# A mixture-of-experts trunk step on one core: fourteen weight slots and 32 units of experts in place of six slots and 38 units

## The chip, the cores and the metric

The kernel runs on one NeuronCore of a Trainium2 chip. The metric is the device time of one execution in microseconds (us). The profiler numbers the engines' work as PE (TensorE matmul), PEld (TensorE weight load), DVE (VectorE), ACT (ScalarE), POOL (GpSimd) and SP (SyncE, which only issues transfers here). All data is float32.

## What is computed

One step of a two-layer trunk over 384 tokens (128 context, 256 latent) of width 1024. Each layer has a mixer and then a mixture of experts with 64 small experts; a router sends every token to six of them. Cut to what the change touches:

```python
def moe(x, router_w, router_bias, w_gate, w_up, w_down, s_gate, s_up, s_down):
    ...
    _, idx = lax.top_k(masked, TOP_K)              # TOP_K = 6 of N_EXPERTS = 64
    wts = jnp.take_along_axis(scores, idx, axis=1)
    wts = wts / (jnp.sum(wts, axis=-1, keepdims=True) + 1e-20) * ROUTED_SCALE
    return routed_experts(x, idx, wts, w_gate, w_up, w_down) + swiglu(x, s_gate, s_up, s_down)

def swiglu(x, wg, wu, wd):
    return (jax.nn.silu(x @ wg) * (x @ wu)) @ wd   # wg, wu: (1024, 256), wd: (256, 1024)
```

An expert has three matrices of 1 MiB each (gate, up, down). All 64 experts get tokens, so 192 MiB of expert weights are read in each layer.

## The kernel before

**Order of a layer.** Every engine runs the same phases: norm, input projection, attention, a scan mixer, `output_projection` (line 1099 on PE), norm, `router` (line 1119 on PE, 1698 on ACT, 2382 on DVE), and `experts` with its loop `sparse` (line 1270 on PE, 1732 on ACT, 2532 on DVE, 2651 on POOL). Two layers follow one another. Layer 0's expert loop runs from about 727 to 1286 us of the profile, layer 1's from about 1908 to 2470 us.

**Ranks and units.** The router counts each expert's tokens and sorts the experts by count, so that an expert has a rank. Experts 0 and 1 are given ranks 0 and 1 whatever their count (`FIXED = 2`), so that their weights can be loaded before the counts are known. The loop works on units of 128 token slots. Ranks 0 to 11 (`BIG = 12`) have a unit each, with up to 128 tokens; the other 52 are paired, with 64 slots each: 38 units. Units 0 and 1 are single ones, the other ten are spread among the pairs, and the last unit is a single one. If a count does not fit its slots, a flag sends all engines to another loop (`dense`, chosen in `by_load`, line 597).

**A unit on PE** (line 1270 on). For unit u: the gate product (8 chunks of 128 rows; in a pair the two experts' products of 64 columns alternate), the turning of unit u-1's hidden rows, the turning of unit u+1's tokens (which POOL gathered, line 2623), the down product of u-1, the up product of u, and small products that pick the tokens of u+3. ACT and DVE move the results from PSUM; POOL scatters the output rows of a unit to DRAM (line 2631), and after the last unit loads them back by token (three transfers of 3 MiB a layer, line 2664), and DVE sums them.

**The ring.** Weights of all phases go through a ring of six slots of 1 MiB (`RING = 6`). SP loads one piece after another in a fixed order (line 356 for experts, 369 for all else), each into the slot of the piece six places before it, once PE has used that one:

```python
for u in range(NU + 1):
    if u < NU: order += [("gate", u, j) for j in range(len(UNITS[u]))]
    if u:      order += [("down", u - 1, j) for j in range(len(UNITS[u - 1]))]
    if u < NU: order += [("up", u, j) for j in range(len(UNITS[u]))]
...
kind, u, j = PIECES[m - loops[l]]          # m: the piece before in that slot
used = {"gate": "gate_used", "up": "up_used", "down": "down_used"}[kind]
sp.wait_ge(sem(used), NU * l + u + 1)      # SP waits until PE has used all of that unit's kind
...
if r == FIXED or r == BIG:                 # the first expert that needs the counts
    sp.wait_ge(sem("loads_sorted"), 2 * l + 1)
```

Ahead of a layer's 192 expert pieces stand four pieces of the output projection and three of the shared expert (gate, up, down). A product waits for all pieces of its unit and kind, so a pair's gate waits for two.

**Other transfers.** ACT issues the loads of small parameters (`load_params`, line 1394). The tile `params` (6176 columns) holds them; those of layer 1 (3.1 MB, most of it the convolution's weights) are issued at the end of layer 0's output projection, from line 1685. The tile `arena` (21056 columns) is shared by all phases; `x_y` (the sum of expert outputs) lies in it, and the last third of the rows that are loaded back goes to the tiles `hT` and `mixed`.

## Time and profile before

| | before |
|---|---|
| three runs, us | 2519.8, 2525.47, 2529.96 (median 2525.47) |
| span of the profiled execution, us | 2522.8 |
| PE / DVE / ACT / POOL busy, us | 2063.3 / 795.7 / 373.1 / 333.0 |
| moved by transfers | 571.21 MB, mean 226 GB/s |
| mean granted clock of PE (1 is 2.4 GHz) | 0.911 |

The span lies 2.7 us below the median. A busy PE is not a PE at its peak, and a share over the whole span mixes stages: the expert loops have the transfers busy throughout, the mixers have them nearly idle. So this kernel is read stage by stage.

### The profile page before, as it was taken

The numbers are of one execution on the slowest core, as the hardware profiler recorded it, in microseconds if no ns is written. First come the engines' busy times: TensorE is split into PE (matmuls) and PEld (weight loads), VectorE is DVE, ScalarE is ACT, GpSimd is POOL, SyncE is SP. The second block draws the span as 40 slices with busy tenths as digits, with TensorE's granted clock in tenths as the row PEclk, the third lists the DMA queues.
The fourth block names the chain that finished last, engine by engine and source line by source line (L and its number), as shares of the span: only waits on it lengthen the run. The fifth ranks groups of instructions, "written<-read, shape, count | busy, mean of one in ns | idle before, by whom it ended". The sixth has DMA issues, their size and how long they took to land.

```text
span 2522.8 us, 37334 instructions
## 1 busy us (share of the span) xinstructions
PE 2063.3 (82%) x15513; PEld 1416.7 (56%) x15513; DVE 795.7 (32%) x1674; ACT 373.1 (15%) x851; POOL 333.0 (13%) x380
## 2 busy tenths in 40 slices
PE   4997899998788888889836998677878888988882
PEld 2445577778655556556523445666755555655551
DVE  1134345562321111111133465555241111111114
ACT  1002322220111111111100124111011111111110
POOL 0000233440011111111100000232001111111100
PEclk8997889998789999999977999788879999999996
DMA  7542222213249999999980122000036999999994
GB/s 305 215 152 73 84 95 96 69 69 105 92 154 412 390 403 394 407 410 398 397 338 34 67 84 76 1 2 10 8 124 221 415 397 403 401 403 403 385 385 180
DMA packets 122402, 571.21 MB, mean 226 GB/s; under 512 B 26352, under 2 KB 30064, under 8 KB 70768
## 3 DMA queue, kind: packets, MB, share of 16 engines
q1 hardware_dynamic: 85392, 496.07, 50.1%
q0 software_dynamic: 26624, 56.67, 5.9%
q10 hardware_dynamic: 10208, 15.95, 1.8%
q8 instruction: 128, 2.10, 0.3%
q14 instruction: 50, 0.41, 0.0%
HBM read 564.36 MB, written 46.20 MB: 242 GB/s over the span
## 4 chain that ended last, share of the span: by engine, by line
PE 55%; DMA 27%; DVE 10%; issue 3%; ACT 1%; PEld 1%; SPq 1%; ACTq 0%; PEldq 0%; POOL 0%; DVEq 0%; POOLq 0%
PE bank L648 51%; DMA ring<-in_exp_w_up 16%; DMA ring<-in_exp_w_down 7%; DVE arena L1810 5%; DMA mixed<-choice_rows 2%; PEld bank L648 1%; PE bank L1277 1%; DVE mixed L1810 1%; DVE hT L1815 1%; PE bank L793 1%; DVE xT L1818 1%; PE bank L897 1%; DMA rope<-in_rope 1%; SPq L356 1%; DMA ring<-in_exp_w_gate 0%
## 5 line engine op out<-in xcount | busy, mean ns | idle before, releaser
L648 PE MATMUL bank<-ring,arena 128*64 128x256 f32 (+4 forms) x5264 | 890.5, 434 | 148.4 <-DMA ring<-in_exp_w_up 65.7
L648 PEld LDWEIGHTS bank<-ring,arena 128*64 128x64 f32 (+2 forms) x5264 | 539.2, 151 | 445.4 <-issue 351.2
L1824 DVE COPY arena<-bank 128x512 f32<-128x512 f32 (+3 forms) x291 | 153.5, 532 | 828.3 <-PE bank L648 453.4
L648 PE MATMUL bank<-arena 64*64 64x64 f32 (+8 forms) x5972 | 335.4, 242 | 52.5 <-DVE arena L1810 37.1
L648 PEld LDWEIGHTS bank<-arena 64*64 64x64 f32 (+3 forms) x5972 | 300.1, 152 | 110.4 <-issue 80.4
L648 PE MATMUL bank<-ring,hT 128*128 128x512 f32 (+2 forms) x672 | 267.1, 555 | 20.3 <-DVE hT L1815 18.2
L648 PEld LDWEIGHTS bank<-ring,hT 128*128 128x128 f32 x672 | 127.3, 197 | 159.9 <-issue 138.8
L2620 POOL TENSOR_TENSOR arena<-arena,consts 64x256 f32<-64x256 f32 x144 | 113.4, 787 | 763.9 <-DVE arena L1824 388.7
L2634 POOL DMA_INDIRECT choice_rows<-arena x76 | 76.3, 1004 | 695.2 <-DVE arena L1824 695.2
L2628 POOL DMA_INDIRECT arena<-token_rows,arena x76 | 77.8, 1023 | 589.3 <-DVE arena L1814 558.5
L1818 DVE SCALAR_TENSOR_TENSOR arena<-bank,arena 128x256 f32<-128x256 f32 (+2 forms) x90 | 45.0, 500 | 343.1 <-PE bank L648 342.8
L648 PE MATMUL bank<-hT,ring 128*128 128x384 f32 x384 | 130.9, 503 | 1.6 <-DVE hT L1824 1.6
L1750 ACT COPY arena<-bank 128x256 f32<-128x256 f32 x76 | 28.4, 374 | 668.9 <-PE bank L1304 668.9
L648 PEld LDWEIGHTS bank<-hT,ring 128*128 128x128 f32 x384 | 105.2, 276 | 23.8 <-issue 4.6
L1810 DVE TENSOR_TENSOR arena<-arena,bank 128x256 f32<-128x256 f32 (+3 forms) x198 | 81.4, 447 | 117.0 <-PE bank L648 114.7
L1810 DVE TENSOR_TENSOR arena<-arena 128x512 f32<-128x512 f32 (+7 forms) x117 | 91.4, 788 | 42.1 <-DMA arena<-choice_rows 34.8
L648 PE MATMUL bank<-arena,consts 128*128 128x512 f32 (+3 forms) x204 | 80.2, 537 | 28.0 <-ACT arena L1377 13.0
L1277 PE MATMUL bank<-consts,arena 128*128 128x128 f32 x608 | 80.6, 277 | 9.7 <-issue 9.7
L1756 ACT COPY arena<-bank 128x512 f32<-128x512 f32 x76 | 44.5, 585 | 281.9 <-PE bank L648 281.9
L1349 PE MATMUL bank<-consts,arena 128*128 128x128 f32 x48 | 10.7, 420 | 82.3 <-DVEq L2579 82.3
L1277 PEld LDWEIGHTS bank<-consts,arena 128*128 128x128 f32 x608 | 70.9, 144 | 11.5 <-issue 11.3
L648 PE MATMUL bank<-ring,cond 128*32 128x512 f32 x384 | 54.4, 670 | 27.8 <-DMA rope<-in_rope 19.6
(169 smaller groups left out, 1429.2 us busy)
## 6 DMA issues: line engine op xcount, KB each, us to landing
ring<-in_exp_w_gate SPq DMA_DIRECT2D x128, 1024.0 KB, 10.2
ring<-in_exp_w_up SPq DMA_DIRECT2D x128, 1024.0 KB, 11.5
ring<-in_exp_w_down SPq DMA_DIRECT2D x128, 1024.0 KB, 11.8
ring<-in_mod_w SPq DMA_DIRECT2D x48, 1024.0 KB, 6.0
ring<-in_od_w_in SPq DMA_DIRECT2D x14, 1024.0 KB, 8.0
arena<-choice_rows POOLq DMA_DIRECT2D x4, 3072.0 KB, 14.2
ring<-in_ev_w_in SPq DMA_DIRECT2D x10, 1024.0 KB, 10.2
ring<-in_ev_w_out SPq DMA_DIRECT2D x4, 1024.0 KB, 4.8
```

The lines of the kernel that those rows point to most:

```text
L356: sp.dma_start(slot(n).rearrange("p (c k) -> p c k", c=c), src[l, bass.ds(expert[r], 1)].rearrange("e (p c) n -> (e p) c n", c=c))\
L648: return nc.tensor.matmul(out, lhsT, rhs, start=start, stop=stop, **kw)
L793: last = nc.tensor.transpose(bank[2 + u % 2][:, k * P:(k + 1) * P], A.p[:, u % DEPTH, k * P:(k + 1) * P], C["ident"])
L1277: last = nc.tensor.transpose(bank[c // 4][:, (c % 4) * P:(c % 4 + 1) * P], g_x[u % 2][:, c * P:(c + 1) * P], C["ident"])
L1750: nc.scalar.copy(g_ht[u % 2], heads(bank[4][:, 0:2 * P], 2)).then_inc(sem("ht_saved"), 1)
L1756: nc.scalar.copy(g_y[u % 2][:, 0:512], bank[5][:, :]).then_inc(sem("slots_saved"), 1)
L1810: return nc.vector.tensor_tensor(out, a, b, op)
L1818: return nc.vector.scalar_tensor_tensor(out=out, in0=a, scalar=s, in1=b, op0=op0, op1=op1)
L1824: return nc.vector.tensor_copy(out, a)
L2620: last = nc.gpsimd.tensor_tensor(inv.off[k % 2][g][p, :, :], inv.nt[g][p, :, p], mask, ALU.mult)
L2628: nc.gpsimd.indirect_dma_start(g_x[u % 2], None, x_rows[l], rows, bounds_check=NTOK - 1, oob_is_err=False).then_inc(sem("gathered", u % 2) ...
L2634: nc.gpsimd.indirect_dma_start(y_rows[l], rows, g_y[u % 2], None, bounds_check=TOP_K * NTOK - 1, oob_is_err=False).then_inc(sem("scattered ...
```

## The change

The ring gets eight more slots, lent by tiles that are idle during the experts: three in `params` and three at the end of `arena` ("early", from the time the output projection has its inputs turned), two at the start of `arena` ("late", once the router has built its first one-hot table). They come in at fixed places of the piece order and go out again at layer 0's end. Three experts have fixed ranks in place of two, and their nine pieces come first. The units are regrouped: 12 single ones (ranks 0 to 11), 14 pairs (12 to 39), 6 of four experts with 32 slots each (40 to 63), spread evenly; the last unit is a pair. The flag gets a third condition for the units of four. To free `params`, layer 1's parameters are loaded after layer 0's last down product; `x_y` moves to `mixed`, and all rows that are loaded back go to `arena`, 3 MiB at a time. The lines not shown write small helper functions out where they were called, join semaphores, and adapt `dense` (which these inputs do not take) and its counts; they issue the same instructions in the same order.

```diff
 RING = 6
+EARLY = 6
+LATE = 2
...
-FIXED = 2
+FIXED = 3
+SMALL = 40
...
-    units, big, pair = [(0,), (1,)], FIXED, BIG
-    spread = (EXPERTS - BIG) // 2 + BIG - FIXED
...
+    kinds = [[(r,) for r in range(FIXED, BIG)], [(r, r + 1) for r in range(BIG, SMALL, 2)],
+             [tuple(range(r, r + 4)) for r in range(SMALL, EXPERTS, 4)]]
+    spread = sorted(((2 * i + 1) / (2 * len(k)), n, unit) for n, k in enumerate(kinds) for i, unit in enumerate(k))
+    return [(r,) for r in range(FIXED)] + [unit for _, _, unit in spread]
...
-    return order
+    fixed = [p for p in order if UNITS[p[1]][p[2]] < FIXED]
+    return fixed + [p for p in order if UNITS[p[1]][p[2]] >= FIXED]
...
+        extra_slots = [params[:, SLOT * i:SLOT * (i + 1)] for i in range(3)]
+        extra_slots += [arena[:, a:a + SLOT] for a in (14912, 16960, 19008, 1536, 3584)]
...
+                if n == q + RING:
+                    order = list(early) + order
+                    first_use.update({n + i: ("early", l) for i in range(EARLY)})
+                if n == q + 2 * RING + RING - 2:
+                    order = order[:2] + list(late) + order[2:]
+                    first_use.update({n + 2 + i: ("late", l) for i in range(LATE)})
+                if n == loops[0] + 3 * EXPERTS:
+                    order = [i for i in order if i < RING]
+                at_slot[n] = order.pop(0)
+                order.append(at_slot[n])
...
+            if n in first_use:
+                kind, l = first_use[n]
+                if kind == "early":
+                    sp.wait_ge(sem("mixedT_saved"), 6 * (l + 1))
+                else:
+                    sp.wait_ge(sem("one_hot_ready"), NU * l + 1)
...
-            return slice(0, P) if len(UNITS[u]) == 1 else slice(64 * j, 64 * (j + 1))
+            n = P // len(UNITS[u])
+            return slice(n * j, n * (j + 1))
...
-                if l + 1 < LAYERS:
-                    load_params(l + 1)
                 load(m_router, w["router_w"][l].rearrange("(p c) e -> p c e", c=J), sem("parts_loaded"))
...
                 nc.scalar.preload_act_table_set("natural_log_exp_and_others")
+                if l + 1 < LAYERS:
+                    act.wait_ge(sem("down_used"), unit_count(l, NU - 1))
+                    load_params(l + 1)
                 end_phase()
```

The first place where the order moves is SP at the start of layer 0's experts, from the shared expert's gate on (line 369, now 388, loads the phases' weights, 356, now 375, the experts'; TENSOR_LOAD reads a rank's expert number). Before:

```order
L369 DMA ring<-in_sh_w_gate 128x2048 [waits ring_released]
L369 DMA ring<-in_sh_w_up 128x2048 [waits ring_released]
L369 DMA ring<-in_sh_w_down 128x2048 [waits ring_released]
L356 DMA ring<-in_exp_w_gate 128x2048 [waits ring_released]
L356 DMA ring<-in_exp_w_up 128x2048 [waits ring_released]
L356 DMA ring<-in_exp_w_gate 128x2048 [waits ring_released]
L356 DMA ring<-in_exp_w_down 128x2048 [waits ring_released]
L356 DMA ring<-in_exp_w_up 128x2048 [waits ring_released]
L353 TENSOR_LOAD arena [waits loads_sorted,ring_released]
```

Now:

```order
L388 DMA ring<-in_sh_w_up 128x2048 [waits ring_released]
L388 DMA params<-in_sh_w_down 128x2048 [waits mixedT_saved]
L375 DMA params<-in_exp_w_gate 128x2048 [waits mixedT_saved]
L375 DMA params<-in_exp_w_up 128x2048 [waits mixedT_saved]
L375 DMA arena<-in_exp_w_gate 128x2048 [waits mixedT_saved]
L375 DMA arena<-in_exp_w_down 128x2048 [waits mixedT_saved]
L375 DMA arena<-in_exp_w_up 128x2048 [waits mixedT_saved]
L375 DMA ring<-in_exp_w_gate 128x2048 [waits ring_released]
L375 DMA ring<-in_exp_w_down 128x2048 [waits ring_released]
L375 DMA ring<-in_exp_w_up 128x2048 [waits ring_released]
L375 DMA ring<-in_exp_w_down 128x2048 [waits ring_released]
L372 TENSOR_LOAD arena [waits loads_sorted,ring_released]
```

Five expert pieces stood ahead of the counts, each behind a phase that released its slot; now nine do, and the first six loads wait only for the turned inputs of the output projection.

The second place is PE in the expert loop: a pair's gate product before, and the first gate product of a unit of four now.

```order
L648 MATMUL bank<-ring,arena 64x256 [waits ring_loaded_4,ring_loaded_5,slot_hidden,xt_saved]
L648 MATMUL bank<-ring,arena 64x256 x15
```

```order
L1308 MATMUL bank<-arena 32x256 [waits ring_loaded_11,ring_loaded_4,ring_loaded_10,ring_loaded_5,slot_hidden,xt_saved]
L1308 MATMUL bank<-arena 32x256
L1308 MATMUL bank<-ring,arena 32x256 x2
L1308 MATMUL bank<-arena 32x256 x2
L1308 MATMUL bank<-ring,arena 32x256 x2
...
```

16 products of 64 columns behind two pieces become 32 of 32 columns behind four pieces, for the same 128 slots.

## Rows read from the trace of the kernel before

**Rows 1.** Chain of waits that ended last, from the page: shares of the span by line.
```profile
PE bank L648 51%; DMA ring<-in_exp_w_up 16%; DMA ring<-in_exp_w_down 7%; DVE arena L1810 5%; DMA mixed<-choice_rows 2%; PEld bank L648 1%; PE bank L1277 1%; DVE mixed L1810 1%; DVE hT L1815 1%; PE bank L793 1%; DVE xT L1818 1%; PE bank L897 1%; DMA rope<-in_rope 1%; SPq L356 1%; DMA ring<-in_exp_w_gate 0%
```
**Rows 2.** Busy time by stretch: layer 0's loop, then its start; columns as headed.
```profile
core 0: us, PE busy (x) PEld busy (x) DVE busy (x) ACT busy (x) POOL busy (x), PEclk, DMA share, GB/s
1000.00:1100.00 100.00, 88.05 (x624) 58.27 (x625) 17.46 (x42) 12.80 (x28) 14.11 (x14) 1.00 1.01 410
...
710.00:720.00 10.00, 10.00 (x36) 4.78 (x35) 1.65 (x6) 1.17 (x2) 1.18 (x2) 0.85 0.16 44
720.00:730.00 10.00, 4.41 (x14) 2.42 (x12) 1.85 (x3) 1.17 (x2) 0.50 (x1) 0.83 0.34 112
760.00:770.00 10.00, 10.00 (x84) 6.42 (x84) 1.87 (x6) 1.25 (x4) 2.02 (x2) 1.00 1.01 370
770.00:780.00 10.00, 7.51 (x60) 4.17 (x60) 2.12 (x6) 1.16 (x2) 1.01 (x1) 1.00 1.01 422
```
**Rows 3.** Transfers of 780 to 1180 us, by queue: packets, MB, share of 16 engines.
```profile
q1 hardware_dynamic: 20058, 146.06, 90.8%
q0 software_dynamic: 7748, 14.20, 9.3%
```
**Rows 4.** Timeline of SP, layer 0: start, us, what was issued, how often.
```profile
642.96 0.43 SPq L356 DMA_DIRECT2D ring<-in_exp_w_gate  x1
...
723.56 13.12 SPq L356 DMA_DIRECT2D ring<-in_exp_w_gate  x2
...
764.32 0.81 SPq L356 DMA_DIRECT2D ring<-in_exp_w_up  x2
```
**Rows 5.** Timeline of PE, start of layer 0's expert loop.
```profile
726.71 1.94 PE L1277 MATMUL bank<-consts,arena 128*128 128x128 f32 x8 [4.61 <-issue]
...
730.72 4.83 PE L648 MATMUL bank<-ring,arena 128*128 128x256 f32 x15 [0.33 <-issue]
...
740.27 3.72 PE L648 MATMUL bank<-ring,arena 128*128 128x256 f32 x16
...
752.28 3.65 PE L648 MATMUL bank<-ring,arena 128*64 128x256 f32 x32
...
764.97 3.67 PE L648 MATMUL bank<-ring,arena 128*64 128x256 f32 x32
...
775.49 3.67 PE L648 MATMUL bank<-ring,arena 128*64 128x256 f32 x32 [1.95 <-DMA ring<-in_exp_w_up]
```
**Rows 6.** Timeline of PE, in the mixer of layer 0: products of 32 columns.
```profile
318.19 1.06 PE L648 MATMUL bank<-ring,cond 128*32 128x512 f32 x8
```
**Rows 7.** Timeline at the end of layer 0's expert loop.
```profile
1273.60 7.30 PE L648 MATMUL bank<-ring,arena 128*64 128x512 f32 x32 [0.89 <-DMA ring<-in_exp_w_down]
...
1282.51 3.70 PE L648 MATMUL bank<-ring,arena 128*128 128x512 f32 x8 [0.46 <-ACT arena L1750]
...
1287.71 0.97 POOL L2634 DMA_INDIRECT choice_rows<-arena  x1 [7.98 <-DVE arena L1824]
1295.07 1.74 POOL L2664 DMA_DIRECT2D arena<-choice_rows  x2 [6.39 <-DMA choice_rows<-arena]
```
**Rows 8.** Stretches: layer 1's parameters load (596.64 to 617 us), layer 0's end, slow clock.
```profile
597.00:600.00 3.00, 2.22 (x6) 1.24 (x5) 0.69 (x1) 0.22 (x1) 0.00 (x0) 0.50 0.99 296
600.00:605.00 5.00, 5.00 (x11) 3.10 (x11) 0.00 (x0) 0.00 (x0) 0.00 (x0) 0.63 0.87 316
605.00:610.00 5.00, 5.00 (x17) 4.87 (x16) 0.74 (x2) 0.00 (x0) 0.00 (x0) 1.00 0.09 22
...
1292.00:1296.00 4.00, 0.00 (x0) 0.00 (x0) 0.00 (x0) 0.00 (x0) 0.93 (x2) 0.50 0.15 58
...
660.00:670.00 10.00, 6.21 (x29) 6.22 (x30) 6.00 (x18) 0.00 (x0) 0.00 (x0) 0.50 0.01 2
```
**Rows 9.** Timeline of PE around the end of layer 1's loop.
```profile
2457.49 7.30 PE L648 MATMUL bank<-ring,arena 128*64 128x512 f32 x32 [1.35 <-DMA ring<-in_exp_w_down]
...
2466.39 3.70 PE L648 MATMUL bank<-ring,arena 128*128 128x512 f32 x8 [0.46 <-ACT arena L1750]
```

More of the change, by code:

```diff
@@ L349, in load_experts @@
                 wait_slot_free(sp, n)
-                if r == FIXED or r == BIG:
+                if r >= FIXED and len(expert) == FIXED:
                     sp.wait_ge(sem("loads_sorted"), 2 * l + 1)
@@ L645, in _ @@
             used = [0]
-            def mm(out, lhsT, rhs, start=True, stop=True, **kw):
-                return nc.tensor.matmul(out, lhsT, rhs, start=start, stop=stop, **kw)
             def end_phase():
@@ L678, in turn_mods @@
                     for half in range(2):
-                        last = mm(bank[b][64 * half:64 * (half + 1), o + 2 * j:o + 2 * j + 2], buf[:, j::J], strips[half])
+                        last = nc.tensor.matmul(bank[b][64 * half:64 * (half + 1), o + 2 * j:o + 2 * j + 2], buf[:, j::J], strips[half], start=True, stop=True)
                 return last
@@ L823, in blocks @@
                     p = block_rows(b)
-                    last = mm(out[p, h, :], lhsT[p, h, :], rhs[p, h, :])
+                    last = nc.tensor.matmul(out[p, h, :], lhsT[p, h, :], rhs[p, h, :], start=True, stop=True)
                 return last
@@ L832, in turn_blocks @@
                             p = block_rows(b)
-                            last = mm(inv.out[g]["turned"][p, h, :], inv.off[0][g][p, h, :], C["ident"][p, p])
+                            last = nc.tensor.matmul(inv.out[g]["turned"][p, h, :], inv.off[0][g][p, h, :], C["ident"][p, p], start=True, stop=True)
                     last.then_inc(inv.sem("turned", g), 1)
@@ L951, in rwkv @@
                         for k in range(TILES):
-                            last = mm(bank[1 + k][:, :], gt_of(k), r_g2)
+                            last = nc.tensor.matmul(bank[1 + k][:, :], gt_of(k), r_g2, start=True, stop=True)
                         last.then_inc(sem("gate_ready"), 1)
@@ L977, in rwkv @@
                         for j in range(4):
-                            last = mm(bank[4 + g][first, 64 * j:64 * j + 64], inv.tt[g][first, j, :],
-                                      r_rs[first, 2 * j + g, :])
+                            last = nc.tensor.matmul(bank[4 + g][first, 64 * j:64 * j + 64], inv.tt[g][first, j, :],
+                                      r_rs[first, 2 * j + g, :], start=True, stop=True)
                         last.then_inc(sem("u_ready"), 1)
@@ L983, in rwkv @@
                         for j in range(4):
-                            last = mm(bank[6 + g][second, 64 * j:64 * j + 64], nr[g][first, j, 0, second],
-                                      r_us[first, 2 * j + g, :])
+                            last = nc.tensor.matmul(bank[6 + g][second, 64 * j:64 * j + 64], nr[g][first, j, 0, second],
+                                      r_us[first, 2 * j + g, :], start=True, stop=True)
                         last.then_inc(sem("cross_ready"), 1)
@@ L1034, in delta @@
                             o = ((i * TILES + t) * 2 + d) * 4
-                            last = mm(bank[6][:, o:o + 4], C[m], d_g[:, t, d, :])
+                            last = nc.tensor.matmul(bank[6][:, o:o + 4], C[m], d_g[:, t, d, :], start=True, stop=True)
                 last.then_inc(sem("gsum_ready"), 1)
```

587 lines of the change are left out of this document (288 added, 299 removed).

## The prediction

> **What bounds the kernel now.** The chain of waits comes first [rows 1]: the loads of expert weights stand in it with 16 and 7% of the span, so the expert loops are worth a look, but a chain that hops between PE and transfers does not say which of the two sets the pace. The busy time by stretch does [rows 2]: from 1000 to 1100 us the 16 transfer engines are busy all the time (share 1.01, 410 GB/s) while PE is busy 88%. So in the loop the transfers are the bound and PE is close behind. At the loop's start it is different: from 710 to 730 us the engines are busy 16 and 34% and move 44 and 112 GB/s; only from 760 us on is the share 1.01. The reader should see a stream of weights that cannot run faster but starts late. Why it starts late is in SP's timeline [rows 4]: a load waits until PE has used the piece six places before it, so ahead of the loop no more than a handful of pieces can be in place, and from 642.96 to 723.56 us SP issues six loads of experts, where the engines could have moved 30 pieces.
>
> **The price of a piece.** In the 400 us from 780 on, the weight queue moved 146.06 MB and took 90.8% of the engines' time [rows 3]: 363.2 us, or 402 GB/s, so a piece of 1.0486 MB costs 2.61 us. The gathers and scatters took the other 9.3%. Their bytes are the tokens' rows, and regrouping does not change them.
>
> **Where the stream stands now.** At 775.49 us PE gets the up pieces of unit 3, for which it had waited 1.95 us [rows 5]. By the piece order these are the 15th and 16th: SP's timeline has 16 expert loads from 642.96 to 764.32 us, the last two of them these [rows 4]. From there on the engines are never free [rows 2]. So the place to compare is: 16 pieces landed at 775.5 us.
>
> **Where it will stand.** The loop cannot start earlier than now, since its first turning of tokens at 726.7 us [rows 5] waits for the router and the shared expert, which the change leaves alone (two short instructions more for the flag, on DVE beside a PE that is busy). Fourteen pieces fit ahead of it. The first six loads go out when the output projection has its inputs, about 598 us, and run beside 44 us of PE work in which the engines are nearly idle (share 0.09 from 605 on [rows 8]); the nine pieces of the three fixed experts are in by 660 us; four more follow the sorted counts at about 702 us, and one the shared expert's end, 723.56 us, where a load stands now [rows 4]. The last five take 13 us, beside the gathers for the first two units; those have until 727 us, and if this cover were gone the loop would start later by what they are late. I cost it at nothing.
>
> Then PE sets the pace. Its gate products of units 1, 2 and 3 start at 740.27, 752.28 and 764.97 us [rows 5], so a unit costs 12.0 us, 12.7 with a pair's small products, whether it holds one expert or two. The first three units are single ones now, so the third is through its gate at about 756 us, and its down product, behind unit 3's gate, ends at about 773 us. That frees the slot of the 9th piece for the 23rd. So at 775.5 us 22 pieces will have landed, and the 23rd is on its way: 6 to 7 more than now. I take 6.5 × 2.61 = **17 us** by which each layer's stream ends earlier. Bounds: the eight extra slots would give 8 × 2.61 = 21 us if none idles; if the stream stops once more for a full ring while PE is behind, 4 pieces, 10 us.
>
> **Does PE keep up afterwards?** 32 units of 12.3 us are 394 us of PE work, where 38 units were 467; the stream from 775.5 on has 170 pieces, 444 us, and, at 9.3 to 90.8, some 45 us of gathers and scatters. So yes, by 100 us a layer. For a unit of four the nearest row has 32 columns too: 8 instructions of 512 columns in 1.06 us [rows 6]. A gate of four experts has 64 of half the length: 8 × 0.53 = 4.2 us, against 3.65 for a pair [rows 5]; between these ends I take 4.2. With 18 such products a layer it is 10 us of PE time that the waits for weights hide. The six gathers and scatters that go cost POOL 1 us each, beside the stream: nothing.
>
> **The loop's end.** Now the last unit is a single one behind a pair: PE gets the pair's down pieces at 1273.60, and has to do that product, the up product of the last unit and its down product, until 1286.21 [rows 7]. Two pieces land after the pair's, so PE ends 12.6 − 5.2 = 7.4 us behind the stream; layer 1 has the same 12.6 us, 2457.49 to 2470.09 [rows 9]. With a pair as the last unit the order is down (1), up (2), down (2): the last two pieces cover the up product, and one product of 3.7 us is left. That gives 7.4 − 3.7 = **3.7 us** a layer (bounds 0 and 7).
>
> **What moves the other way.** Layer 1's parameters now load after layer 0's last down product, and the loop's rows are loaded back at the same time: 9.4 MB, 23.5 us at 402 GB/s, on the path. Where they load today the engines are busy 0.99 × 3 + 0.87 × 5 = 7.3 us, and little after that [rows 8]; some of it is the output projection's own weights. Today's end of the loop has 4 us with a share of 0.15 [rows 8], while the last scatter is awaited [rows 7]. So the cost lies between 0 (the scatter's wait hides it) and 11 us; I take **6**, nearer the 7.3. ACT issues these loads for some 20 us, as it does today, and is waited for only at the layer's end, after the rows are loaded and summed. Their first use comes after two blocks of the next input projection. Layer 1 has no such load.
>
> **Sum.** 2 × (17 + 3.7) − 6 = 35.4 us, from the profiled span of 2522.8: 2487.4. The median of the runs shown is 2.7 above that span, so **2490 us**, 1.4% faster.
>
> **The rivals.** *The early start is given back* (0.14). What speaks for it: a unit of four holds four slots of a kind until PE has used all four, and the end of layer 0 has loads on top of each other. If half of the 35 us is lost, 2508 us. Against: ten slots remain for the stream while four are held, and ten pieces are 26 us of transfers.
>
> *A deeper queue makes the stream faster* (0.07). From 770 to 780 us it ran at 422 GB/s [rows 2], against 402 on average. At 420 a piece costs 2.50 us, so 192 of them 21 us less a layer: 2490 − 43 = 2447 us. Against: the share is 1.01 already at the slower rate, so nothing waits for a load to be issued. The Trainium skill (DMA: Bandwidth & Descriptors, Specifications) states a fabric ceiling of 435 GB/s; by it a layer's 192 pieces would take 463 us. The rows never reach that figure.
>
> *PE loses its clock and becomes the bound* (0.10): slower. After 4.6 us without work the first gate ran 15 instructions in 4.83 us where 16 take 3.7 later [rows 5], and from 660 to 670 us the clock is 0.50, which is 1.2 GHz, although PE is busy 6.2 of 10 us [rows 8]. A unit of four waits for four pieces, 10.4 us, for products of 4 us, three times. The price: at 1.2 GHz a unit costs 24.6 us, 787 us a layer. It decides where the mean clock in the loop falls below 394/555 = 0.71 (today's loop lasts 730.7 to 1286.2 us); at 0.65 a layer's loop takes 606 us, 51 more, and the kernel 2627 us. Against: at 75% busy the clock is still 1.00 [rows 2], a PE that is behind has no gaps, so its clock comes back, and the ring holds 36 us of work. The Trainium skill speaks for this rival (TensorE: Matmul & The Clock Gate, HAM oscillation): a loop whose products per tile are shorter than its wait for weights starts every tile at the low clock. Rows 8 agree that short busy stretches can run at 1.2 GHz; no row shows a loop of this kind.
>
> *The other loop is taken*: a count above 32 at rank 40, or above 64 at rank 12, would send all engines to `dense`. Worked out from the reference with its inputs, these counts are 27 and 50 in layer 0, 26 and 55 in layer 1. No chance.
>
> **How the numbers follow.** The forecast has 0.69. Its own range, from the bounds: gains of 10 to 21 and 0 to 7 us a layer and a cost of 0 to 11 give 2469 to 2517. The measurement tells no less than 0.5%, 12.6 us, from no change: faster is below 2512.8. The forecast counts as faster with 0.67 and as no change with 0.02, the deeper queue as faster with 0.07, the early start given back as either with 0.07; the slow clock as slower with 0.09, as no change with 0.01. That makes 0.81, 0.10 and 0.09. The range of 8 in 10 is 2464 to 2514; it leaves out the slow clock, the middle of the deeper queue and the last of the forecast's own bounds.
>
> **What would show it.** Right: the share reaches 1.00 while PE is still in the first three units; the first stop of PE for weights comes after 800 us in place of 775; each loop ends 18 to 24 us earlier counted from its first turning of tokens; a weight load takes over 20 us to land in place of 11, since more of them are queued; PE's busy share in the loop falls to about 75% with the clock near 1. In the gap between the loops the rows loaded back land some us later than 35 us after the last down product. Wrong: a stretch in the middle of a loop with a share well below 1 (the ring is full or SP is late), a clock below 0.8 there, or gathers that PE waits for.

## The result, and the profile after

The changed kernel takes **2509.5 us** (median of four runs, 2507.9 to 2512.3) where the kernel before, beside it on the same chip, takes 2525.7 us (2519.8 to 2530.0): a ratio of 0.994, with a 95% interval of 0.9924 to 0.9957. That is 16 us less, 0.6%, where 35 us were forecast. The profiled execution took 2510.4 us with a span of 2508.6.

Where the time went is read from the timelines, between events that both traces have. A loop runs from its first turning of tokens to the end of its last down product; the gap after it, to the first turning of the summed rows (line 1349 before, 1368 after).

| stretch, us | before | after | difference |
|---|---|---|---|
| start to layer 0's first turning of tokens | 726.7 | 734.0 | +7.3 |
| layer 0's loop | 559.5 | 537.1 | -22.4 |
| gap after it | 42.9 | 64.2 | +21.3 |
| to layer 1's first turning of tokens | 579.4 | 581.8 | +2.4 |
| layer 1's loop | 561.6 | 537.3 | -24.3 |
| gap after it | 39.4 | 39.2 | -0.2 |
| to the end | 13.3 | 14.9 | +1.6 |

So both loops became shorter by what was forecast for them (18 to 24 us), and layer 1 kept it. Layer 0 gave nearly all of it back in the gap, and 7 us were lost before its loop began. The 2.4 us between the layers and the 1.6 us at the end were not followed up.

The page of the kernel after: PE is busy 104 us less than before. In the chain SP itself (SPq) rose from 1% [rows 1] to 5%: in mid loop it now takes SP some 2 us to issue one load of weights, where it took 0.34.

```profile
span 2508.6 us, 36756 instructions
PE 1959.7 (78%) x15393; PEld 1309.3 (52%) x15393; DVE 766.9 (31%) x1606; ACT 351.2 (14%) x803; POOL 307.0 (12%) x354
PE 47%; DMA 29%; DVE 11%; SPq 5%; issue 4%; ACT 1%; PEld 1%; PEldq 0%; ACTq 0%; POOL 0%; DVEq 0%; POOLq 0%
```

The timeline of PE at the start of layer 0's loop answers to [rows 5]. After the first gate, which runs slowly as it did before, units follow each other every 11.9 to 12.6 us, and the first product that waits long for a weight stands at 821.53 us, 87.5 us after the first turning; before, a wait of 1.95 us stood 48.8 us after it. A gate product of a unit of four (32 columns, from 796.93 us) was through at about 800.6 us: 3.7 us, the price of a pair, not the 4.2 that the prediction took.

```profile
734.02 1.94 PE L1296 MATMUL bank<-consts,arena 128*128 128x128 f32 x8 [6.20 <-issue]
736.93 6.44 PE L1308 MATMUL bank<-params,arena 128*128 128x256 f32 x16 [0.98 <-DVE arena L2550]
...
748.08 3.72 PE L1308 MATMUL bank<-arena 128*128 128x256 f32 x16
...
760.21 3.70 PE L1308 MATMUL bank<-ring,arena 128*128 128x256 f32 x16
...
772.13 3.67 PE L1308 MATMUL bank<-ring,arena 128*64 128x256 f32 x32
...
796.93 0.41 PE L1308 MATMUL bank<-arena 128*32 128x256 f32 x2
...
800.19 0.39 PE L1308 MATMUL bank<-arena 128*32 128x256 f32 x2
...
821.53 0.40 PE L1308 MATMUL bank<-arena 128*64 128x256 f32 x1 [2.48 <-DMA ring<-in_exp_w_up]
```

Busy time by stretch in the loop answers to [rows 2]. Where it was 1.01 and 410 GB/s from 1000 to 1100 us, it is 1.01 and 413 GB/s now, and 420 near the start. Over the four stretches from 800 to 1200 us PE is busy 75 to 81%, at a granted clock of 0.89 to 0.91; two of them:

```profile
800.00:900.00 100.00, 76.79 (x650) 46.83 (x642) 13.80 (x32) 10.98 (x24) 11.09 (x11) 0.91 1.02 420
...
1000.00:1100.00 100.00, 81.15 (x622) 49.81 (x614) 14.31 (x35) 10.07 (x23) 12.09 (x12) 0.89 1.01 413
```

Transfers of 780 to 1180 us by queue answer to [rows 3] (q1 has the weights, q0 the gathers and scatters): 150.25 MB in 91.0% of the time are 413 GB/s, where it was 402.

```profile
q1 hardware_dynamic: 20627, 150.25, 91.0%
q0 software_dynamic: 6635, 14.37, 9.2%
```

**The gap in layer 0.** Timeline of the kernel after, from the last down product on; the line that answers to [rows 7] is the one at 1283.93 us.

```profile
1267.47 3.65 PE L1336 MATMUL bank<-ring,arena 128*64 128x512 f32 x16 [0.82 <-DMA ring<-in_exp_w_down]
...
1271.66 0.45 ACTq L1405 DMA_DIRECT2D params<-in_d_qn  x1
...
1272.15 7.11 ACTq L1405 DMA_DIRECT2D params<-in_d_kn  x1
1272.63 0.97 POOL L2646 DMA_INDIRECT choice_rows<-arena  x1 [8.67 <-DVE arena L2556]
1279.29 16.23 ACTq L1405 DMA_DIRECT2D params<-in_c_onorm  x1
1283.93 2.55 POOL L2673 DMA_DIRECT2D arena<-choice_rows  x3 [10.33 <-DMA choice_rows<-arena]
...
1301.97 3.52 ACTq L1405 DMA_DIRECT2D params<-in_c_dt_bias  x1
1309.67 7.52 DVE L2584 TENSOR_TENSOR mixed<-mixed,arena 128x1024 f32<-128x1024 f32 x6 [37.82 <-DMA arena<-choice_rows]
...
1335.32 5.02 PE L1368 MATMUL bank<-consts,mixed 128*128 128x128 f32 x24 [64.19 <-DVEq L2591]
```

The same two ends in the kernel before:

```profile
1305.98 7.52 DVE L1810 TENSOR_TENSOR arena<-arena 128x1024 f32<-128x1024 f32 x6 [19.05 <-DMA arena<-choice_rows]
...
1329.15 5.28 PE L1349 MATMUL bank<-consts,arena 128*128 128x128 f32 x24 [42.95 <-DVEq L2579]
```

The last scatter is issued at 1272.63 us, and the loads of the rows wait for it until 1283.93: 11.3 us, where it took 7.4 [rows 7]. The first add starts 25.7 us after those loads were issued, where it took 10.9; and the adds take 25.7 us in place of 23.2. That is 3.9 + 14.8 + 2.5 = 21.2 us. ACT's queue issues the parameters from 1271.29 to 1305.5 us, one of 64 KB taking 16 us to issue. Busy time in that stretch shows that it is not bytes that are short: from 1280 to 1300 us the transfer engines are busy 49 and 76%, while three queues (the next projection's weights, ACT's parameters, POOL's rows) have work outstanding.

```profile
1280.00:1290.00 10.00, 0.00 (x0) 0.00 (x0) 0.00 (x0) 0.00 (x0) 2.55 (x3) 0.50 0.49 148
1290.00:1300.00 10.00, 0.00 (x0) 0.00 (x0) 0.00 (x0) 0.00 (x0) 0.00 (x0) 0.50 0.76 256
1300.00:1310.00 10.00, 0.00 (x0) 0.00 (x0) 0.33 (x1) 0.00 (x0) 0.00 (x0) 0.50 1.01 365
```

Layer 1 has the same end without parameters to load, and its gap did not change. That gives the theory: **the loads of parameters, not the ring, cost layer 0 its 21 us**. Its rival: the longer queue of weights is what the rows wait behind.

### The profile page after: what moved, and what is told of

Read it like the earlier page. It is cut to its first block, busy times and chain, and to the rows that moved or that the text cites. A ratio compares the mean times of both kernels' runs of the same rounds, so it can differ in the third digit from the quotient of the medians.

```text
span 2508.6 us, 36756 instructions
## 1 busy us (share of the span) xinstructions
PE 1959.7 (78%) x15393; PEld 1309.3 (52%) x15393; DVE 766.9 (31%) x1606; ACT 351.2 (14%) x803; POOL 307.0 (12%) x354
## 4 chain that ended last, share of the span: by engine, by line
PE 47%; DMA 29%; DVE 11%; SPq 5%; issue 4%; ACT 1%; PEld 1%; PEldq 0%; ACTq 0%; POOL 0%; DVEq 0%; POOLq 0%
PE bank L735 8%; DMA ring<-in_exp_w_down 7%; PE bank L1308 7%; DMA arena<-in_exp_w_gate 6%; DMA ring<-in_exp_w_gate 5%; PE bank L843 5%; SPq L375 4%; PE bank L1336 4%; PE bank L1132 3%; DMA ring<-in_exp_w_up 3%; DMA arena<-choice_rows 3%; DMA arena<-in_exp_w_down 3%; PE bank L1160 2%; PE bank L687 1%; PE bank L717 1%
## 5 line engine op out<-in xcount | busy, mean ns | idle before, releaser
L1308 PE MATMUL bank<-ring,arena 128*64 128x256 f32 (+2 forms) x1728 | 260.7, 431 | 75.5 <-DMA arena<-in_exp_w_gate 30.1
L1308 PE MATMUL bank<-arena 128*64 128x256 f32 (+2 forms) x1632 | 298.0, 430 | 25.8 <-DMA ring<-in_exp_w_gate 15.6
L1308 PEld LDWEIGHTS bank<-ring,arena 128*64 128x64 f32 (+2 forms) x1728 | 164.4, 149 | 147.3 <-issue 117.7
L1308 PEld LDWEIGHTS bank<-arena 128*64 128x64 f32 (+2 forms) x1632 | 176.7, 150 | 78.3 <-issue 48.0
L1308 PE MATMUL bank<-params,arena 128*64 128x256 f32 (+2 forms) x736 | 146.1, 438 | 54.5 <-DMA arena<-in_exp_w_up 30.1
L843 PE MATMUL bank<-arena 64*64 64x64 f32 x4032 | 152.3, 233 | 33.5 <-DVE arena L2115 16.6
L843 PEld LDWEIGHTS bank<-arena 64*64 64x64 f32 x4032 | 140.6, 147 | 65.1 <-issue 58.1
L1308 PEld LDWEIGHTS bank<-params,arena 128*64 128x64 f32 (+2 forms) x736 | 92.9, 161 | 95.6 <-issue 82.8
L1336 PE MATMUL bank<-ring,arena 128*64 128x512 f32 (+2 forms) x464 | 119.0, 685 | 25.4 <-DMA ring<-in_exp_w_down 24.0
L1336 PE MATMUL bank<-arena 128*32 128x512 f32 (+2 forms) x272 | 102.5, 646 | 15.9 <-DMA ring<-in_exp_w_down 6.5
```

Source lines behind the costliest of these rows:

```text
L843: last = nc.tensor.matmul(out[p, h, :], lhsT[p, h, :], rhs[p, h, :], start=True, stop=True)
L1308: last = nc.tensor.matmul(bank[2 + u % 2][part, o:o + FF], g_xt[u % 2][:, c, part], rows(loops[l] + PIECE_AT[kind, u, j], J, FF)[:, c, :], ...
L1336: last = nc.tensor.matmul(bank[5 + half][part, :], g_ht[u % 2][:, c, part], rows(loops[l] + PIECE_AT["down", u, j], 2, D)[:, c, 512 * half ...
```

## Experiments on the gap

In the diffs, SP's `sp_load` issues one of the eight parameter loads. All runs but the seventh, which is the kernel before itself, were timed beside the kernel before, whose medians were 2525.6 to 2529.7 us. The diffs are shortened.

**Parameters after the rows.** SP loads them once the rows of the choices have landed; ACT no longer does.

```diff
-                if l + 1 < LAYERS:                       # ACT, experts(l)
-                    act.wait_ge(sem("down_used"), unit_count(l, NU - 1))
-                    load_params(l + 1)
+                if n == at["in", 1, 0] + RING:           # SP, after six loads of the next projection
+                    for t in range(TILES): sp.wait_ge(sem("choices_loaded", t), 16)
+                    sp_load(...)                         # the eight loads
```

> Layer 1's parameters are loaded by SP after the rows of the choices have landed, in place of ACT at the last down product. Theory (the parameter loads collide with the rows loaded back): in layer 0 the time from the last down product's end to the first turning of the summed rows falls from 64.2 us to 43 to 47, and the kernel takes 2489 to 2493 us. Rival (the loads of a ring of 14 slots lag behind on some transfer engines, and the rows queue behind them whatever the parameters do): it stays above 57 us and the kernel above 2502 us. In both, layer 1 keeps its 39 us, and the loops their 537 us. Second question: if the 7 us by which layer 0's first turning of tokens came later belong to the program, it stands at 734 us here too; if they are chance, it stands anywhere from 726 to 734.

Measured: 2490.6 us (2481.8 to 2495.5), ratio 0.985 (0.983 to 0.988). Gap in layer 0: 45.5 us; layer 1: 39.2; loops 537.0 and 537.5. The first turning stood at 736.5 us, later than either answer to the second question had it. The theory holds: 19 of the 21 us come back when these loads leave the gap.

**The projection's loads as well.** The wait on the choices is put ahead of the first of the six loads (`n == at["in", 1, 0]`).

> As the run before, and the first six loads of layer 1's input projection also wait until the rows of the choices have landed. Theory (everything else that is loaded in that gap delays the rows): layer 0's gap comes down to layer 1's 39 to 41 us, 3 us below the run before, and the kernel takes 2486 to 2490 us. Rival (the projection then waits for its own weights): gap 39 to 41 us, but the first projection product comes more than 5 us later after it, and the time is that of the run before or above.

Measured: 2485.5 us (2483.8 to 2487.0), ratio 0.984 (0.983 to 0.986). The gap is 38.8 us, as short as that of layer 1 (39.4). Its timeline:

```profile
1265.59 3.65 PE L1357 MATMUL bank<-ring,arena 128*64 128x512 f32 x16 [0.46 <-ACT arena L1786]
...
1273.98 2.54 POOL L2691 DMA_DIRECT2D arena<-choice_rows  x3 [2.25 <-DMA choice_rows<-arena]
1284.87 7.52 DVE L2602 TENSOR_TENSOR mixed<-mixed,arena 128x1024 f32<-128x1024 f32 x6 [14.89 <-DMA arena<-choice_rows]
...
1300.25 6.59 SPq L409 DMA_DIRECT2D ring<-in_od_w_in  x6
1306.88 1.11 SPq L382 DMA_DIRECT2D params<-in_c_conv  x1
...
1308.02 4.20 PE L1389 MATMUL bank<-consts,mixed 128*128 128x128 f32 x24 [38.78 <-DVEq L2609]
```

The wait that was put in costs nothing that shows: from the summed rows to layer 1's first turning it is 583.3 us, where the run with the parameters alone has 583.1. The medians of the two runs are 5 us apart, but their intervals overlap; that the gap closed by 6.7 us is what the profiles show.

**The same move in the kernel before.** Six slots, 38 units, and `load_params` moved from the output projection to the end of `experts`.

> The kernel before (six slots, 38 units) with this one part of the change: layer 1's parameters load after layer 0's last down product. Theory (the parameter loads alone do it): layer 0's gap grows from 42.9 us to 55 to 64, and the time from 2525.7 to 2537 to 2547 us. Rival (it takes the deep ring's lagging loads as well): gap 43 to 50 us, time 2526 to 2533 us.

Measured: 2553.0 us (2548.8 to 2553.7), ratio 1.011 (1.009 to 1.012): 27 us slower, 6 more than the theory's range allows. The gap is 64.4 us, the kernel after's to 0.2 us, so the longer queue has no part in it. (The gap grew by 21.5 us. Of the 28 us by which the profile's span is longer than the first profile's, 6.4 stand before the loop; see below.)

```profile
1301.12 10.08 ACTq L1389 DMA_DIRECT2D params<-in_c_onorm  x1
1306.07 1.74 POOL L2665 DMA_DIRECT2D arena<-choice_rows  x2 [10.73 <-DMA choice_rows<-arena]
...
1334.13 7.52 DVE L1811 TENSOR_TENSOR arena<-arena 128x1024 f32<-128x1024 f32 x6 [40.53 <-DMA arena<-choice_rows]
```

**Which of the parameters.** Two runs split the loads: the convolution's 2304 KB at the last down product and the seven small ones after the rows, and the reverse.

> Of the eight parameter loads only the largest (the convolution's 2304 KB, in long rows) goes out at layer 0's last down product; the seven small ones (some 770 KB, most in rows of 256 to 1024 bytes) wait for the rows of the choices. The gap in layer 0 is 64.2 us with all eight early and 45.5 us with none. Theory (it is the many short packets that hold the transfer engines up): gap 45 to 50 us, time 2490 to 2496 us. Rival (bytes, as the prediction priced it: three quarters of them are here): gap 57 to 62 us, time 2502 to 2508 us.

> The complement of the run before: the seven small parameter loads go out at the last down product, the convolution's waits for the rows of the choices. Theory (short packets): gap 57 to 64 us, time 2502 to 2510 us. Rival (bytes): gap 48 to 52 us, time 2493 to 2498 us.

Measured: with the large one early 2495.1 us (2492.8 to 2501.2) and a gap of 51.1 us; with the seven small ones early 2512.2 us (2511.7 to 2513.6) and 68.7 us. So the large load, three quarters of the bytes, costs 5.6 us over the 45.5 of neither, a little above the theory's range. The small ones cost 23, above its range too and more than all eight together (18.7), so the prices do not add up. In that run the last scatter, 512 KB at most, needs 22 us to land:

```profile
1270.70 12.71 ACTq L1418 DMA_DIRECT2D params<-in_c_onorm  x1
1270.99 0.97 POOL L2658 DMA_INDIRECT choice_rows<-arena  x1 [8.81 <-DVE arena L2568]
...
1293.08 2.54 POOL L2685 DMA_DIRECT2D arena<-choice_rows  x3 [21.13 <-DMA choice_rows<-arena]
1315.06 22.79 DVE L2596 TENSOR_TENSOR mixed<-mixed,arena 128x1024 f32<-128x1024 f32 x18 [44.85 <-DMA arena<-choice_rows]
```

ACT's queue in the two runs (packets, MB, share of the 16 engines' time), first with the large load early (1274 to 1304 us), then with the small ones (1270 to 1310 us):

```profile
q10 hardware_dynamic: 144, 2.36, 19.8%
...
q10 hardware_dynamic: 2800, 0.80, 7.6%
```

The large load's packets take 5.9 us of the engines' time, about what the gap grew by. Those of the small ones take 3.0, and the gap grew by 23: from 1270 to 1293 us, while the scatter is awaited, the engines are busy 54% of the time. That these seven loads hold the other queues up is shown. What they hold up in the engines or in the issuing is not, nor whether it is their short rows or the number of loads and packets; no run took that apart.

## Experiments on the loops

**Fourteen slots without units of four** (`SMALL = EXPERTS`: 38 units).

> The change with 14 slots, but with 38 units and no unit of four (the flag for the other loop tests rank 12 alone). Theory (the slots ahead of the loop give the head start, and a last unit that is a pair gives the tail; fewer units only spare PE time that was hidden): loops of 535 to 541 us in both layers, 22 pieces landed 48.8 us after the first turning of tokens, time 2506 to 2513 us. Rival (fewer units are what shortens the loop): loops above 545 us, time above 2520 us.

Measured: 2508.8 us (2504.2 to 2508.9), ratio 0.993 (0.991 to 0.995); loops 538.5 us in both layers, 22 pieces 48.8 us after the first turning. So the loops owe their gain to the slots with the nine pieces that come first, and to the pair at the end, which this run has too; six units fewer are worth 1.3 us a layer.

**The units with six slots** (`EARLY = LATE = 0`, parameters back in the output projection).

> The change's 32 units with the old ring of six slots, and the parameters loaded beside layer 0's output projection again. Theory (the units are worth nothing by themselves and a unit of four needs the slots): no head start, 15 to 17 pieces landed 48.8 us after the first turning; with four of six slots held by a unit of four until it is through, the stream stops at each, 3 to 10 us for each of six units: loops of 575 to 620 us, time 2555 to 2640 us. Rival (the stream runs through them all the same and only the tail gains): loops of 554 to 558 us, time 2516 to 2522 us.

Measured: 2665.8 us (2661.0 to 2670.4), ratio 1.055 (1.052 to 1.057), loops of 623.8 and 620.5 us, at the theory's end and a little over; the time is 26 us over it. 14 pieces had landed at the compared place. The units of four need the longer ring: without it they cost some 60 us a layer. Busy time by stretch shows the stream stopping:

```profile
1000.00:1100.00 100.00, 64.87 (x528) 37.04 (x528) 11.13 (x28) 7.32 (x16) 9.08 (x9) 0.81 0.88 352
```

**Why 413 to 420 GB/s are not faster than 402.** Counted from the first turning of tokens, 16 pieces had landed at 48.8 us before, and 22 after: a head start of six, where six to seven were forecast. But from there to the last piece, 176 pieces took 502.9 us before (2.86 us each) and 170 took 484.4 us after (2.85): the higher rate bought nothing. The trace tells why. It records sixteen updates of each load's semaphore, which I read as one for each transfer engine that is through with its share; the last runs below bear this out. These are the sixteen times, in us from the issue, of one piece in mid loop (issued at 1039.1 us before, 1024.6 after):

```
before  4.9  5.2  5.4  5.4  5.5  6.6  6.8  7.0  7.3  7.6  7.7  7.9  8.2  8.3  8.6 10.3
after   7.3  7.4  8.9 10.4 10.7 12.7 14.4 18.3 20.9 22.3 22.6 22.8 23.6 25.1 28.2 29.1
```

With a queue of 14 pieces the engines run apart by some 20 us. The early ones move bytes of later pieces, which the GB/s count; but a piece has landed when the last engine is through, so the slowest engine sets the pace, and at the loop's end the others stand idle. Counted from 780 to 1180 us, 139 pieces landed whole in either kernel, while the single updates add up to 139.1 pieces before and 142.7 after. In the kernel after the share falls to 0.46 with pieces still outstanding:

```profile
1240.00:1250.00 10.00, 7.55 (x56) 4.58 (x55) 1.15 (x2) 1.70 (x4) 0.00 (x0) 1.00 0.99 404
1250.00:1260.00 10.00, 9.46 (x54) 6.45 (x53) 0.72 (x2) 0.79 (x3) 0.99 (x1) 1.00 0.46 186
```

What makes one engine slower? The weights are spread evenly, with as many bytes for each of the 128 partitions; the gathers and scatters need not be, as empty slots move nothing (14.4 MB in the 400 us above; with all 128 slots of each unit it would be about 25). An expert's tokens fill its slots from the first on, so late partitions of each part are empty. Five runs lay the slots over the partitions in other orders; all that changes is the constant that a token's place is compared with (`where` in `one_hot`). The edit of the last of them:

```diff
-                where = C["slot_index"][:, 0:slots]...
+                a = c0 + SLOTS_AT[max(slots, 64)] + max(slots, 64) * (u % 2)
+                where = consts[:, a:a + slots]...        # a table of the wanted order
```

*First order: even over the groups of eight partitions*, in the best version so far and in the kernel before.

> The run with the parameters and the projection's loads held back (2485.5 us), with one more edit: the slots of each expert are laid over the partitions in another order (slot s of n at partition s mod (n/8) times 8 plus s div (n/8)), so that filled and empty slots lie evenly over the groups of eight partitions. Theory (the rows of a gather or scatter go to a transfer engine by their group of eight partitions; empty slots move nothing, so by the routing counts of layer 0 the busiest group has 256 rows where the mean is 144, and the engine that serves it sets the pace of every weight piece): the worst group falls to 161 rows, 95 rows x 2 x 4 KB = 0.78 MB less on that engine, 30 us at its 26 GB/s; loops of 503 to 515 us in place of 537, the spread between the first and the last engine's end of a piece below 10 us in place of 20, time 2425 to 2445 us. Rival A (rows go to the engines in turn, by partition mod 16): the new order puts 256 rows on one engine where the old one had 173, loops of 550 to 565 us, time above 2505 us. Rival B (the lag has nothing to do with the rows): loops of 535 to 539 us, time 2481 to 2490 us.

> The kernel before with the new order of the slots alone. Theory (as above; with six slots the engines can run apart by less, but the slowest still sets the pace over the whole loop): loops of 525 to 540 us in place of 559, time 2455 to 2490 us. Rival A: loops of 570 us and more, time above 2545 us. Rival B: loops of 557 to 562 us, time 2519 to 2531 us.

Measured: 2501.8 us (2495.1 to 2502.9) where the same kernel in the old order took 2485.5, loops of 545.7 and 544.8; and 2562.7 us (2555.7 to 2565.1), ratio 1.012 (1.009 to 1.015), loops of 581.9 and 577.5. So the order matters, and this one is worse: my first rule, one engine for each group of eight partitions, was wrong. Its sixteen times (piece issued at 1031.8 us) fall into eight and eight:

```
 7.6  7.8  7.9  8.1  8.4  8.4  8.5  9.0 26.3 26.4 26.8 28.1 29.1 29.2 29.4 29.6
```

*Second order: every second part from the far end*, again in both.

> The run with the parameters and the projection's loads held back (2485.5 us), with the slots of every second unit of one, and of the second part of a pair and the second and fourth part of a unit of four, laid over the partitions from the far end. In the run with the evenly spread groups of eight the 16 ends of a piece fell into eight early and eight late ones, which is what partition mod 16 gives; by that rule the busiest engine has 173 rows a layer now (mean 144), and 148 in this order. Theory (the engine with the most rows sets the pace): 25 rows x 2 x 4 KB at 26 GB/s are 8 us, less by as much as the other order cost less than its rows (8 us where 26 were expected): loops of 528 to 534 us in place of 537, the ends of a piece within 12 us of each other in place of 20, time 2469 to 2481 us. Rival (the pace is set by something else, and the order only shows who is late): loops of 535 to 539 us, time 2482 to 2489 us.

> The kernel before with the same order of the slots (second part of each pair and every second single from the far end). The evenly spread groups of eight cost it 19 to 22 us a layer. Theory: the busiest engine loses 25 rows, 4 to 8 us a layer: loops of 551 to 556 us in place of 559, time 2508 to 2519 us. Rival: loops of 557 to 562 us, time 2520 to 2531 us.

Measured: 2467.8 us (2459.6 to 2473.1), ratio 0.977 (0.974 to 0.980), loops of 528.9 and 530.0, but the sixteen times still some 15 us apart in mid loop (median; 12 were expected at most); and 2501.2 us (2497.5 to 2506.3), ratio 0.989 (0.986 to 0.993), loops of 550.6 and 549.4. The theory's direction holds, its size in the long ring too; in the short one the gain of 26 us is above the 8 to 19 stated. That the ends did not close up speaks against partition mod 16, the rule behind this order.

*Third order: even over the engines by another rule.* The Trainium skill (DMA: Bandwidth & Descriptors, The descriptor swizzle) gives one for a transfer to 128 partitions: groups of four partitions go to one engine, partitions 32 apart within a half share it, and each half has eight engines of its own. By it the first order puts 236 to 253 rows on each of eight engines and 32 to 57 on the others (by the reference's routing counts of layer 0), which would be the two groups seen, and its busiest engine has 20 rows more than the old order's 233: 20 x 8 KB at 26 GB/s (a sixteenth of the 413), an estimate of 6 us, where the loop grew by 9.

> As the run with every second part from the far end, with another order of the slots, which tells two rules apart: slot s of a unit of one goes to engine s mod 16 by the rule engine = 8 x (partition div 64) + (partition div 4) mod 8, slot s of a pair or of a unit of four to engine s mod 8 of its half by the same rule, and in every second unit the engines are taken from the far end. Busiest engine of layer 0, in rows of the 2304 (mean 144): by that rule 233 in the kernel after the change, 253 with the groups of eight spread (eight engines of 236 to 253 and eight of 32 to 57), 176 with the reversed parts, 148 here; by partition mod 16 these are 173, 256, 148 and 198. Theory (that rule): 28 rows x 2 x 4 KB less than in the reversed order, up to 9 us: loops of 519 to 526 us in place of 529, the ends of a piece within 8 us of each other, time 2448 to 2463 us. Rival (partition mod 16): loops of 537 to 546 us, time 2482 to 2502 us.

Measured: **2452.7 us** (2443.0 to 2454.3), ratio 0.969 (0.966 to 0.972), loops of 522.3 and 521.0 us. The sixteen times close up to 3.3 us (piece issued at 1018.9 us), and the 170 pieces after the first 22 take 467.7 us, 2.75 us each:

```
25.1 25.4 25.4 25.6 25.6 25.6 25.8 26.3 26.5 26.5 27.5 27.6 27.8 28.0 28.2 28.4
```

```profile
900.00:1000.00 100.00, 78.17 (x601) 45.12 (x600) 13.82 (x32) 10.81 (x24) 11.09 (x11) 0.88 1.02 419
1000.00:1100.00 100.00, 83.76 (x650) 50.68 (x647) 16.07 (x40) 10.97 (x24) 12.63 (x13) 0.91 1.02 419
```

The rule of the Trainium skill agrees with this run, which partition mod 16 would have made slower than the old order. Fourteen slots, the parameters and the projection's loads after the rows, and this order are the best version that was run, 57 us faster than the changed kernel. That the tokens' rows load the engines unevenly by their partitions, and that the busiest one sets the pace, is shown by three orders in the long ring and two in the short. The price of a row is not shown: by the rule the busiest engine has 253 rows in the first order and 148 in the third, which by the same estimate would be 33 us; the loop of layer 0 fell by 23.

## The seven us before the loop

Up to layer 0's output projection PE and DVE run the same instructions in both kernels, but from 300 to 330 us the one before was granted full speed, 2.4 GHz, with PE 93% busy, and the one after was not, with PE as busy. The kernel before:

```profile
300.00:310.00 10.00, 8.75 (x162) 6.59 (x160) 4.83 (x12) 3.70 (x9) 7.06 (x11) 1.00 0.26 85
320.00:330.00 10.00, 9.45 (x225) 7.16 (x222) 6.52 (x15) 2.28 (x8) 1.62 (x2) 1.00 0.80 267
```

The kernel after:

```profile
300.00:310.00 10.00, 9.07 (x89) 5.73 (x91) 3.50 (x8) 3.27 (x7) 5.78 (x8) 0.66 0.00 0
320.00:330.00 10.00, 9.12 (x196) 7.04 (x192) 6.24 (x11) 3.04 (x8) 3.94 (x4) 0.87 0.34 108
```

Is it the program or chance? The kernel before was profiled again.

> The kernel before, unchanged, for a second profile. Its first one had the first turning of tokens of layer 0 at 726.7 us; the five profiles of other kernels had it at 732.8 to 736.5 us, with the same instructions up to there and a lower granted clock from 300 to 330 us. If chance decides the clock there, this one stands anywhere from 726 to 737 us and the span moves with it; if it belongs to the program, it stands at 726 to 728 us again.

Measured (one run): 2524.5 us, span 2522.6, first turning at 729.9 us, with clocks of 0.83, 0.83 and 1.00 in the three stretches of 10 us from 300. So the first profile was an early one: the same kernel moves by 3.2 us from one execution to the next, and its clock there moves too. That chance makes up the whole difference is not shown. The five profiles of kernels with six slots and 38 units have the first turning at 726.7 to 733.2 us; of the ten others nine have it at 732.2 to 738.4, and one (the order with reversed parts) at 724.2, the earliest of all. And the kernel before with the parameters moved is 27 us slower in the median of four executions, where its gap grew by 21.5 and the stretch after it by 1.8. The chance of a single execution should not stand in such a median, so a part may belong to the program; through what, no run shows. Of the 7.3 us, 5.6 were there by 696 us. The last 1.6 stand where PE enters the loop (6.20 us of idle time put down to issue, in place of 4.61 [rows 5]), and 1 to 2 us lie there in every kernel of the changed family. The gathers for the first two units, where the prediction saw a risk, are not their cause: they had landed by 725.8 us, 8 us before the first turning. The cause is open.

## Why the prediction was wrong

The loop terms held, step by step; the step that failed is **what moves the other way**. From the forecast's 35.4 us to the 14.2 of the two profiles, 15.1 are lost in the gaps, 7.3 before the loop and 4.0 after the loops, and the loops gained 5.3 more than forecast.

- **Where it will stand.** 22 pieces at the compared place were forecast and 22 landed. The last piece lands 533.2 us after the first turning in place of 551.7: 18.5 us, where 17 were taken. The price of a piece, 2.61 us, was not its pace (2.86 us, by the slowest engine and the rows between), and six pieces at 2.86 make the 17 us that six and a half at 2.61 made: that these two errors cancelled is luck.
- **The loop's end.** PE ends 3.9 us behind the last piece, where it ended 7.8: a gain of 3.9 us, forecast 3.7.
- **Does PE keep up.** It did, with a first long wait 87.5 us after the first turning; the run with 38 units shows that fewer units were not needed for it.
- **What moves the other way.** Taken at 6 us with a bound of 11, measured at 21.3. The price was read where these loads run beside a computing PE and next to no other transfer: there their share of the engines [rows 8] was the whole cost, since nobody waited. At layer 0's end the scatter, the loads of the rows and the next projection's weights wait beside them. The bound of 11 was not a bound, because it priced busy time, and the loss was in time when the engines were not busy. A warning stood in the prediction itself, and was set aside because nobody waits for ACT: these loads took it 20 us to issue even in quiet. At layer 0's end they took 34.
- **The change leaves alone what comes before the loop.** True of the instructions, not of the time: a single profile of each kernel put 7 us between them, 5.6 of them in a stretch where the granted clocks differ. The sum was made against one execution, which was an early one; how much of the 7 us the program itself costs is open.
- **The rivals.** *The early start is given back*, at 2508 us, hit the number by luck, since it took half of the gain without working the half out. One of its two reasons, loads on top of each other at layer 0's end, was right; its other reason, units of four that hold slots, was not (14 slots with 38 units take the same time). It had been given 0.14, too little for a collision that had been seen but priced as bytes. *A deeper queue makes the stream faster* was half right: the rate rose to 413 to 420 GB/s, under the ceiling of 435 that the Trainium skill (DMA: Bandwidth & Descriptors, Specifications) states, but pieces did not land faster until the tokens' rows were even; then a loop became 15 us shorter still, where 21 had been worked out. *PE loses its clock* did not come: 0.87 to 0.91 in the loops where it was 0.97 to 1.00, which cost nothing that shows: the run with 38 units has 0.98 and loops 1.3 us longer. The rule of the Trainium skill (TensorE: Matmul & The Clock Gate, HAM oscillation) agrees with these rows as to the direction; it decided nothing.

Of what was to show it, most came: the first long wait for weights stood after 800 us, weight loads took 28 to 29 us to land, the loops ended 22 and 24 us earlier, and PE's share fell to 75 to 81%. Two did not: the share of the transfer engines reached 1.00 only from 785 us on, when PE was past the fixed units (0.65 to 0.96 in the stretches of 5 us from 750), and PE's clock was 0.87 to 0.91, not near 1. The rows loaded back landed 56 us after the last down product in place of 35, and "some us later" was the sentence that should have been a number.

## What to carry to other kernels

A transfer that is moved is priced by who will wait beside it, not by its bytes or by the engines' busy share where it ran alone: seven small loads in short rows held up everything else here, and holding the parameters back behind the urgent loads was worth 19 us, more than the change itself. Rate is not pace: where loads are split over sixteen engines, look at the sixteen ends of one of them, and if they run apart, find which other transfer loads the engines unevenly. And where a term is below 10 us of 2500, one profile of each kernel is not enough to place it.

## What the runs showed of the hardware

- The engines that share a load are not kept together: with six pieces queued the sixteen ends of one lie some 5 us apart, with fourteen some 20 us, while the GB/s read 402 and 413 to 420 and a piece lands every 2.86 and 2.85 us.
- The rows of an indirect gather or scatter go to the engines by their partition. Three orders of the same rows give loops of 545.7, 528.9 and 522.3 us in layer 0 where the old one gives 536.4; the order by engine closes the ends from some 20 us to some 4.
- Seven loads of together some 770 KB, in short rows, delayed a 9.4 MB transfer and the scatter ahead of it by 23 us. Their packets took 3.0 us of the engines' time, and the engines were busy 54% of the time while the scatter was awaited. One load of 2304 KB in long rows cost 5.6 us.
- A product of four parts of 32 columns takes PE 3.7 us, as one of two parts of 64 and one of 128 columns do (3.67 and 3.72).
- The granted clock of the same instructions differs between executions of one kernel: from 300 to 310 us it was 1.00 in one and 0.83 in the other, and the loop began 3.2 us later.
